# First tile of a routed expert layer: rows and weights placed by matmuls with position matrices instead of through DRAM

**Profile.** One profiled execution on the slowest core, in us unless ns is written; L12 is line 12 of the kernel. 1 busy time (PEld: TensorE's weight loads), 2 busy tenths in 40 slices (PEclk: granted clock), 3 DMA queues, 4 the chain that ended last, 5 costly groups with the idle time before them and its releaser, 6 DMA issues.

```text
span 2839.2 us, 36072 instructions
## 1 busy us (share of the span) xinstructions
PE 2671.1 (94%) x13798; PEld 2149.5 (76%) x13798; DVE 1256.2 (44%) x2329; ACT 1206.9 (43%) x1762; POOL 982.0 (35%) x437
## 2 busy tenths in 40 slices
PE   7998999899998999999979999999979999986999
PEld 5774886688886888888868767888858877765887
DVE  3555505443234222223255154532349235345997
ACT  3555523423234243434335334232353355345775
POOL 3221542344443323323306423454532345431000
PEclk9998999999999999999999999999988999998999
DMA  4111331233324322222113312333223422229997
GB/s 153 60 45 45 119 119 36 70 103 90 103 78 153 90 75 75 60 75 72 49 60 119 104 45 74 101 92 104 75 63 109 154 69 62 82 93 336 393 397 274
DMA packets 321193, 317.68 MB, mean 112 GB/s; under 512 B 16506, under 2 KB 278027, under 8 KB 320564
## 3 DMA queue, kind: packets, MB, share of 16 engines
q1 hardware_dynamic: 318740, 307.72, 33.4%
q0 software_dynamic: 2288, 7.88, 0.7%
q10 hardware_dynamic: 16, 0.03, 0.0%
HBM read 307.68 MB, written 19.48 MB: 115 GB/s over the span
## 4 chain that ended last, share of the span: by engine, by line
issue 48%; PE 33%; POOL 16%; ACT 1%; DVE 1%; SPq 1%; DMA 0%; POOLq 0%; ACTq 0%; DVEq 0%
POOL wl L685 12%; PE ps L2007 10%; PE ps L2009 10%; PE ps L2008 10%; POOL wl L682 4%; PE ps L2003 1%; SPq L623 1%; PE ps L2318 1%; DMA e_cw<-sorted_cw 0%; PE ps L2396 0%; PE ps L2415 0%; PE ps L2386 0%; PE ps L2363 0%; POOLq L690 0%; PE ps L2301 0%
## 5 line engine op out<-in xcount | busy, mean ns | idle before, releaser
L682 POOL TENSOR_TENSOR wl<-raw,wh 128x1024 fp32r<-128x1024 f32 (+1 forms) x191 | 453.1, 2372 | 1563.8 <-ACT wh L749 1563.7
L2007 PE MATMUL ps<-xh,wh 128*128 128x512 f32 x1680 | 680.3, 405 | 58.4 <-issue 29.7
L2008 PE MATMUL ps<-xh,wl 128*128 128x512 f32 x1680 | 664.7, 396 | 0.0
L2009 PE MATMUL ps<-xl,wh 128*128 128x512 f32 x1680 | 664.7, 396 | 0.0
L685 POOL TENSOR_TENSOR wl<-raw,wh 128x1024 fp32r<-128x1024 f32 (+1 forms) x191 | 478.4, 2505 | 0.0
L749 ACT ACTIVATE wh<-raw 128x1024 fp32r<-128x1024 f32 (+1 forms) x191 | 198.6, 1040 | 584.7 <-PE ps L2009 573.3
L2007 PEld LDWEIGHTS ps<-xh,wh 128*128 128x128 f32 x1680 | 321.8, 192 | 153.5 <-issue 60.3
L2009 PEld LDWEIGHTS ps<-xl,wh 128*128 128x128 f32 x1680 | 321.3, 191 | 70.1
L2008 PEld LDWEIGHTS ps<-xh,wl 128*128 128x128 f32 x1680 | 322.2, 192 | 63.4
L2007 PE MATMUL ps<-ah,wh 128*128 128x512 f32 x608 | 239.6, 394 | 5.3 <-DVE X L1527 2.4
L2009 PE MATMUL ps<-al,wh 128*128 128x512 f32 x608 | 236.7, 389 | 0.0
(11 more groups left out here) (360 smaller groups left out, 4056.7 us busy)
## 6 DMA issues: line engine op xcount, KB each, us to landing
raw<-in_ffn_w_in SPq DMA_DIRECT2D x88, 512.0 KB
raw<-in_dil_w_qkv SPq DMA_DIRECT2D x72, 512.0 KB
e_raw<-in_w_gate SPq DMA_DIRECT2D x56, 512.0 KB, 8.4
e_raw<-in_w_up SPq DMA_DIRECT2D x56, 512.0 KB, 10.1
e_raw<-in_w_down SPq DMA_DIRECT2D x56, 512.0 KB, 10.3
raw<-in_w_in SPq DMA_DIRECT2D x42, 512.0 KB
raw<-in_xatt_w_kv SPq DMA_DIRECT2D x32, 512.0 KB
raw<-in_ffn_w_out SPq DMA_DIRECT2D x32, 512.0 KB
```

The source lines that it names most:

```text
L682: pool.tensor_tensor(wl[:, s, 0:4, 0:n], raw[:, s, 0:4, 0:n], wh[:, s, 0:4, 0:n].bitcast(F32), ALU.subtract)
L2007: pe.matmul(dst, stat_h, mov_h, start=first, stop=False)
L2008: pe.matmul(dst, stat_l, mov_h, start=False, stop=False)
L2009: return pe.matmul(dst, stat_h, mov_l, start=False, stop=last)
```

**Timings so far.**

| | us |
|---|---|
| median of 3 runs | 2844.17 |
| lowest to highest | 2841.84 to 2846.36 |
| profiled execution, its own time | 2840.95 |
| its span in the trace | 2839.2 |
| TensorE busy in the span | 2671.1 (94%) |
| VectorE busy | 1256.2 (44%) |
| ScalarE busy | 1206.9 (43%) |
| GpSimd busy | 982.0 (35%) |

**Reference program.**

```
def hier_moe(h, w_rg, b_rg, w_re, b_re, w_gate, w_up, w_down):
    xf = h.reshape(b * t, d)
    g_logits = (xf @ w_rg + b_rg).astype(f32)
    g_sel = jnp.argmax(g_logits, axis=-1)
    ...
    e_in_group = jnp.take_along_axis(e_logits, g_sel[:, None, None], axis=1)[:, 0]
    top_v, top_i = lax.top_k(e_in_group, EXPERT_TOPK)
    top_w = jax.nn.softmax(top_v, axis=-1) * g_w
    ...
    for e in range(N_EXPERTS):
        hid = jax.nn.silu(xf @ w_gate[e]) * (xf @ w_up[e])
        y = y + combine[:, e:e + 1] * (hid @ w_down[e]).astype(f32)
```

**Modification.** Beside p_row, the row that each token gets, VectorE now keeps the same value as a float (row_at) and compares it with the numbers 0 to 127. This gives one position matrix for each block of 128 tokens (first_tile: tokens x places of tile 0). TensorE multiplies the token-major rows e_tok by these four matrices, summing in PSUM, and so gets tile 0 sorted and with its features on the partitions at once. The expert weights of tile 0 (e_cw0) come from m_cw in the same way. SyncE no longer loads tile 0 of sorted_x. It issues units 6 and 7 ahead of the load of e_cw (before: 6 to 11). VectorE and ScalarE take the two halves of tile 0 in between units 2 and 3. The scatter to DRAM still writes all rows.

```
-ROUTE = P + 48 + TT
+ROUTE = 2 * P + 48 + TT
...
+        e_cw0 = at("e_cw0", A0 + 52.8125, [P, PER_GROUP])
+        first_tile = at("first_tile", 110, [P, TT, P])
...
+        def turn_bank(tile, half):
+
+            return 2 if (tile, half) == (0, 0) else 6
...
             sp.wait_ge(x_sent, 16 * TT)
-            for tile in range(2):
-                sorted_rows(tile)
-            for v in range(6, 12):
+            sp.wait_ge(e_xtr, 2)
+            sorted_rows(1)
+            for v in range(6, 8):
                 expert_weights(v, EXPERT_UNITS[v][1] // PAIRS)
             sp.wait_ge(cw_sent, 16 * TT)
             sp.dma_start(e_cw[:], sorted_cw.rearrange("(s p) e -> p s e", p=P)).then_inc(cw_in, 16)
...
-                if v >= 12:
+                if v >= 8:
...
+            take_turn(0, 0)
             expert_high(2)
+            take_turn(0, 1)
             act.wait_ge(chunk_done, 2 * UNITS)
             expert_high(3)
...
             dve.tensor_tensor(p_row[:], near_row, beyond, ALU.add).then_inc(p_step, 1)
+            dve.tensor_tensor(row_at, near_row, beyond, ALU.add).then_inc(placed, 1)
             own(p_step, 16)
             dve.tensor_copy(p_group[:], group_at).then_inc(p_step, 3)
+            own(placed, 1)
+            for t in range(TT):
+                dve.tensor_scalar(first_tile[:, t, :], places, row_at[:, t:t + 1], None, ALU.is_equal).then_inc(placed, 1)
...
-            expert_low(2)
-            expert_low(3)
...
-                if g == 0:
+                if g == PAIRS:
                     dve.wait_ge(cw_in, 16)
...
-                                             scalar=e_cw[:, tile, 2 * q + e:2 * q + e + 1], in1=e_sg[:, g % 2, e],
+                                             scalar=(e_cw[:, tile] if tile else e_cw0)[:, 2 * q + e:2 * q + e + 1], in1=e_sg[:, g % 2, e],
...
-            for half in range(2):
-                sorted_low(0, half)
+            sorted_low(0, 0)
+            expert_low(2)
+            sorted_low(0, 1)
+            dve.wait_ge(p_mm, TT + 2)
+            dve.tensor_copy(e_cw0[:], ps[:, 4, 2 * P:2 * P + PER_GROUP]).then_inc(placed, 1)
+            expert_low(3)
...
-            pe.wait_ge(x_row, TT)
-            for turn in TURNS[0:2]:
-                take_turn(*turn)
+            pe.wait_ge(placed, TT + 1)
+            for half in range(2):
+                pe.wait_ge(x_row, (2, TT)[half])
+                for c in range(4):
+                    for t in range(TT):
+                        feature = e_tok[:, t, :].rearrange("p (q k) -> p k q", k=KC)[:, 4 * half + c]
+                        mm = pe.matmul(ps[:, turn_bank(0, half), c * P:(c + 1) * P], feature, first_tile[:, t, :],
+                                       start=t == 0, stop=t == TT - 1)
+                mm.then_inc(e_xtr, 1)
+            pe.wait_ge(r_step, 30)
+            for t in range(TT):
+                mm = pe.matmul(ps[:, 4, 2 * P:2 * P + PER_GROUP], first_tile[:, t, :], m_cw[:, t, 0:PER_GROUP],
+                               start=t == 0, stop=t == TT - 1)
+            mm.then_inc(p_mm, 1)
```

More of the change, by code:

```diff
@@ L120, in tables @@
     tokens = t[:, None] + P * np.arange(TT)[None, :]
-    route = np.concatenate([(t[:, None] < t[None, :]).astype(f), np.broadcast_to(bases, (P, 48)), tokens], axis=1).astype(f)
+    route = np.concatenate([(t[:, None] < t[None, :]).astype(f), np.broadcast_to(bases, (P, 48)), tokens,
+                            np.broadcast_to(t, (P, P))], axis=1).astype(f)
     spare_rows = np.zeros((P, TILES, PER_GROUP + 1), f)
@@ L333, in program @@
             sem("e_" + n) for n in ("hi", "lo", "done", "xtr", "xhi", "xlo", "silu", "prod", "htr", "hhi", "hlo"))
-        y_sb, x_turn, x_row, r_sent = (sem(n) for n in ("y_sb", "x_turn", "x_row", "r_sent"))
+        y_sb, x_turn, x_row, r_sent, placed = (sem(n) for n in ("y_sb", "x_turn", "x_row", "r_sent", "placed"))
         r_in = [sem("r_in0"), sem("r_in1")]
@@ L1323, in _, with take_turn @@
             act.activation(m_g[:, 7], m_g[:, 6], ACT.Exp).then_inc(r_act, 1)
+            def take_turn(tile, half):
+                act.wait_ge(e_xtr, 2 * tile + half + 1)
+                act.activation(e_xh[:, tile % 2, 4 * half:4 * half + 4],
+                               ps[:, turn_bank(tile, half)].rearrange("p (c q) -> p c q", q=P), ACT.Copy).then_inc(e_xhi, 1)
+            take_turn(0, 0)
             expert_high(2)
+            take_turn(0, 1)
             act.wait_ge(chunk_done, 2 * UNITS)
             expert_high(3)
[L1328 to L1331, removed]
             def hidden_silu(g):
@@ L1857, in _ @@
             ends, passed, group_at = p_w[:, 108:112], block_of(p_w[:, 112:121], 3, 3), p_w[:, 121:124]
+            row_at, places = p_w[:, 124:128], consts[:, 48 + TT:48 + TT + P]
             rank_ps, count_ps = block_of(ps[:, 0, 0:16], 4, 4), ps[:, 0, 16:20]
@@ L1939, in sorted_low @@
                 c = slice(4 * half, 4 * half + 4)
-                dve.tensor_tensor(e_xl[:, tile % 2, c], ps[:, 6].rearrange("p (c q) -> p c q", q=P),
+                dve.tensor_tensor(e_xl[:, tile % 2, c], ps[:, turn_bank(tile, half)].rearrange("p (c q) -> p c q", q=P),
                                   e_xh[:, tile % 2, c].bitcast(F32), ALU.subtract).then_inc(e_xlo, 1)
@@ L1949, in hidden_product @@
                     dve.wait_ge(e_htr, g - 1)
+                own(placed, TT + 2)
                 dve.wait_ge(e_silu, g + 1)
@@ L2502, in take_turn @@
             def take_turn(tile, half):
-                pe.wait_ge(lines_in[tile % 2], 64 + 16 * (tile // 2) + 16)
-                if tile or half:
-                    pe.wait_ge(e_xlo, 2 * tile + half)
+                pe.wait_ge(lines_in[tile % 2], 64 + 16 * ((tile + 1) // 2))
+                pe.wait_ge(e_xlo, 2 * tile + half)
                 by_rest = e_rows[:, tile % 2, :].rearrange("p (q k) -> p k q", k=KC)
```

**Predicted.** The prediction took TensorE, idle in two waits at tile 0 and then busy, as the bound. Its sum of 19 to 22 us, less 3 to 5 us for the weight stream, gave a 17 us gain: 2827 us, range 2820 to 2837.

**After the run.** Change in run time: -0.32%.

| | before | after |
|---|---|---|
| median of 14 runs, us | 2841.7 | 2833.49 |
| lowest to highest, us | 2837.98 to 2846.36 | 2828.27 to 2838.44 |
| profiled execution: its own time, us | 2840.95 | 2834.82 |
| profiled execution: span, us | 2839.2 | 2833.0 |

The ratio after to before is 0.9968, with a 95% interval of 0.9962 to 0.9975: the kernel became 8.2 us faster by the medians.

The account below looks back on a forecast made before the run.

Parts of the forecast that it names:

- Removing the first wait: Before the first expert matmul, 19.02 us idle for tile 0's rows through DRAM: first expert matmul 12.6 us earlier.
- Removing the second wait: At the first products, TensorE idle while routing weights come back through DRAM: the 6.2 us go.
- The slow matmuls behind the two waits: TensorE's slow start of matmuls after idleness should shrink, worth an estimated 1 to 3 us.
- The sum on TensorE, 19 to 22 us: On TensorE, both waits removed plus less slow matmul start: 19 to 22 us in total.
- The deduction for the stream, 3 to 5 us: At units 6 and 7, weights asked for only after the scatter, DMA engines already full: 3 to 5 us off.
- The rival, 2851 us: Weight stream already sets the end; low-clock position matmuls hold up units 2 and 3: about 2851 us; chance of slower 0.02.

**Why the prediction was right in direction and too large in size.**

**The cause of the measured outcome.** The change took two idle times from TensorE. One was the 19.0 us in which the token rows of tile 0 went through DRAM, and the other the 6.2 us in which the expert weights did. That let the expert layer run ahead until it met a limit that the kernel before never reached: the stream of weights, which the DMA engines deliver at about 397 GB/s. Measured from a common mark to the last matmul, the expert layer shrank from 277.3 to 268.3 us. With the down weights loaded in part, which lightens the stream by about a sixth, the changed kernel's stretch fell to 260.9 us, while the kernel before stayed at 277.2 us under the same edit. So about 7.4 us of what the change freed were taken back by the stream. In the changed kernel ScalarE waits 52.0 us in total for weights. In the kernel before, the last weights had come about 5.5 us ahead of their use.

**Where TensorE lost the 7.4 us.** TensorE turns the products of each pair of experts once, 28 times in all, and these turns are marks along the layer. The changed kernel is 16.4 us ahead of the kernel before at the second turn of products, and with the lighter stream it is still 16.4 us ahead at the last matmul. With the full stream 2.4 us go in small waits up to the last turn but one. Another 3.6 us go at the last turn, where TensorE waits for the last unit of weights and the work on it, and 1.4 us behind that wait, where the granted clock was 0.50 for 3 us. So two thirds of the loss stand at one place, the end.

**Where the 9.0 us came from.** Seen from the stream, they are an earlier end of the loads plus the reserve. The last weights are there 256.5 us after the mark instead of about 261.4, some 5 us sooner. The reserve of about 5.5 us, less 1.4 us for the slow matmuls at the end, makes the other 4 us. Two things would explain the 5 us by estimate. The stall at the first products had kept the buffers full and let the DMA engines fall to 262 GB/s for 10 us; that pause is gone, worth about 3.4 us of transfer time ((397 - 262) / 397 of 10 us). And tile 0's rows are no longer read back (0.5 MB, 1.3 us at 397 GB/s). This split is arithmetic on two profiled executions; no run took it apart.

**Removing the first wait, point by point.** The forecast had the first expert matmul 12.6 us earlier, from 36 position matmuls at 0.27 us. It came 6.5 us earlier. The direction was right and the term of the sum was mis-sized: the 32 position matmuls took 15.4 us, or 0.48 us each. They load every eighth feature of a token row as the stationary operand, and the weight load took 335 ns a record. With 128 neighbouring features it took 192 ns, and the same matmuls fit into 7.0 us from first to last start. "SBUF — State Buffer" of the Trainium skill says, in its section "Door 1: The DMA port swizzle", that SBUF has 16-byte lines and that each access that crosses to a new line pays a penalty; with a step of 32 bytes every element is on a new line, and the trace agrees, with 335 against 192 ns.

This error had no measurable part in the outcome. With the contiguous operand the first expert matmul came another 8.1 us earlier, the last one stood at 268.3 us again (the same to 0.1 us by chance), and the kernel took 2834.3 us.

**Removing the second wait.** It went in full, as forecast: TensorE has no stall at the first products, and the slow matmuls behind it are gone.

**The slow matmuls behind the two waits.** They were forecast at 1 to 3 us and were worth 3.8. From the first expert matmul to the first turn of products, without the wait, it is 11.0 us instead of 12.5, and from that turn to the next 6.1 instead of 8.4.

**The sum on TensorE, 19 to 22 us.** This was the forecast for the two waits and the slow matmuls together. It was too large. Where the stream didn't limit, TensorE gained 16.4 us (277.3 against 260.9 us): 6.5 by the earlier start, 6.2 by the second wait and about 3.8 by the slow matmuls. The 6.1 us too much on the start outweighed the too small term for the slow matmuls. With a contiguous operand and the lighter stream it was 19.4 us, which lies in the range by luck: the start came 14.6 us earlier there, and 5.1 us were lost again ahead of the first turn of products.

**The deduction for the stream, 3 to 5 us.** The forecast took this off its sum because the weights of units 6 and 7 are asked for only when the scatter of the rows has ended. This is the step that failed in the forecast of 2827 us, beside the term for the first wait. The mechanism was named, but it was looked for at these two units only, and so it was too small: the stream took 7.4 us from a start that was itself 6 us later than forecast. Units 6 and 7 cost TensorE nothing in the changed kernel, although unit 6 was asked for 2.3 us later than before, counted from the mark; the loss came at the end of the layer. With the contiguous operand, where TensorE starts 2 us sooner than the forecast had it, the units asked for behind the scatter did bind: nearly all of the 8.1 us were gone by the third turn of products. The DMA engines' load could have been worked out over the whole layer instead. A unit of 1.05 MB takes 2.64 us at 397 GB/s. The rows, residuals and results of a tile (three times 0.52 MB in 12 units) add 0.33 us, which makes 2.97 us per unit by this estimate. In the changed kernel ScalarE's roundings of the units started 2.96 us apart on average ((2814.00 - 2576.91) / 80). TensorE alone needs 2.87 us, as the lighter stream shows ((2817.85 - 2576.56) / 84). So the stream is the slower of the two over the whole layer, and only the reserve hid it. The profile of the kernel before had a sign of it: the median time from issue to landing of the weight loads rose from 5.5 to 7.6 us between 2600 and 2660 us to 9.9 to 11.8 us between 2720 and 2820 us.

**The two parts overlap.** With the expert weights alone by matmul the expert layer was 7.5 us shorter (2833.8 us in all, ratio 0.9975, interval 0.9966 to 0.9985), and with the rows alone 7.0 us (2833.2 us, 0.9975, 0.9965 to 0.9986). Both together made 9.0 us and not 14.5. The four small weight matmuls, 1.0 us of TensorE, bring nearly all of it; the 15.4 us of position matmuls for the rows add 1.5 us in the profiled executions, and nothing that the medians show. The table counts the us from the mark. At the second turn of products the kernels with both parts, with the weights alone and with the rows alone are 16.4, 8.9 and 14.4 us ahead of the kernel before, and the end draws them together:

| | before | both parts | both, lighter stream | weights alone | rows alone |
|---|---|---|---|---|---|
| first expert matmul | 26.0 | 19.6 | 19.6 | 25.5 | 19.6 |
| second turn of products | 53.1 | 36.7 | 36.7 | 44.3 | 38.7 |
| last turn but one | 266.1 | 252.1 | 249.7 | 257.2 | 253.0 |
| last turn of products | 271.8 | 261.4 | 255.4 | 264.3 | 262.0 |
| last matmul | 277.3 | 268.3 | 260.9 | 269.8 | 270.3 |

**The rival, 2851 us.** It was wrong. It had the stream of weights set the end already and the position matmuls run at the low clock. They ran at a granted clock of 1.00, as they follow the turns of X at once, and the kernel before was not bound by the stream: lightening it changed nothing (ratio 1.0004, interval 0.9995 to 1.0013). Its first half names the limit that the changed kernel met.

**What to carry to other kernels.**

Before an idle time is removed from the head of a long pipelined stage, compare what one step of the stage costs each resource over its whole length. If transfers per step take about as long as compute, the idle time is only worth the reserve that the transfers still have and what it had cost them. The rest comes back as waits for transfers, here the longest one at the very end, where matmuls at half the clock came on top. When two waits of such a stage can be removed, try the cheaper one alone first: here four matmuls of 8 columns did nearly all that 36 did. And a probe that lightens the suspected resource is best run on both kernels, since it shows not only that the limit is there but that it is new.

**What the runs showed of the hardware.**

- From 2600 to 2800 us the DMA engines delivered 392 to 399 GB/s in every window (10 to 40 us long) of the four kernels that load all weights and have no pause (the changed one, the one with the contiguous operand, and the two with one part each). "HBM Reference" of the Trainium skill, under "Specifications (TRN2)", puts a core that streams alone at about 425 GB/s and its share with both cores streaming at about 358; the 397 measured here for a mix of loads, gathered rows and stores lies between the two.
- A weight load of 128 fp32 columns at a step of 8 elements took 335 ns and one at a step of 1 took 192 ns. The spacing of the matmul records rose from 0.11 to 0.24 us.
- TensorE's first expert matmul took 0.49 us at a granted clock of 1.00 where position matmuls ran ahead of it, and 0.78 us after the idle time of the kernel before, in whose window from 2577 to 2590 us the granted clock was 0.75 on average (1.00 is the level of 2.4 GHz, 0.50 that of 1.2 GHz).
- Waits of TensorE of nearly the same length, each before the last turn of products, were not followed by the same clock. After 3.39 us in the changed kernel the granted clock was 0.50 for 3.0 us, and after 3.14 us in the kernel with the rows alone for 5.6 us. After 3.44 us in the kernel with the contiguous operand it stayed at 1.00. The half clock cost 1.4 and 2.8 us there, against 2.0 us between the whole stretches of these two kernels.
